# Earlier choice pieces, one-hot groups spread over pairs 29 to 61, sixteen of them wholly on DVE, and the dense PSUM setting ahead of the last pair

## The chip, the cores and the metric

The kernel runs on one NeuronCore of a Trainium2 chip: TensorE (PE in the profile, PEld its weight loads), VectorE (DVE), ScalarE (ACT), GpSimd (POOL) and SyncE (SP), and 16 DMA engines. The metric is the device time of one execution in microseconds, lower is better.

## What is computed

Two transformer blocks in a row on 512 tokens of width 1024. Only the last part of the second block is touched by the change, the product-key experts:

```python
q = (xf @ w_pq).reshape(n_tok, P_HEADS, 2, P_DHALF)
s = jnp.einsum('thpd,phkd->thpk', q, sub_keys)
top_s, top_i = lax.top_k(s, P_TOPK)
cand_s = (top_s[:, :, 0, :, None] + top_s[:, :, 1, None, :]).reshape(n_tok, P_HEADS, P_TOPK * P_TOPK)
cand_i = (top_i[:, :, 0, :, None] * N_KEYS + top_i[:, :, 1, None, :]).reshape(n_tok, P_HEADS, P_TOPK * P_TOPK)
best_s, pos = lax.top_k(cand_s, P_TOPK)
idx = jnp.take_along_axis(cand_i, pos, axis=-1)
gate = jax.nn.softmax(best_s.astype(jnp.float32), axis=-1).astype(x.dtype)
...
u = expert_u[it]
h = jax.nn.gelu(jnp.einsum('td,tkd->tk', xt, u), approximate=False)
v = expert_v[it]
return jnp.einsum('tk,tkd->td', gt * h, v)
```

Each token picks 16 of 16384 experts for each of 8 heads, so 128 rows of two tables (together 8 KB a row), with a gate for each. The result is added to the residual and normalised.

## The kernel before

The 512 tokens are four tiles of 128. Tiles 0 and 3 fetch their expert rows with gathers (an indirect DMA of 128 rows, 1 MB, issued by POOL at L3034, one for each of 128 choices). Tiles 1 and 2 (`DENSE`) pass through all 16384 experts instead, in 128 dense steps of 128 experts, with a gate that is zero for experts not chosen.

**The gathered stage** is a loop over 64 pairs of choices of tile 0, which every engine runs through in its own order. In a pair, DVE takes two dot products of gathered rows with the tokens (`dot`, L2850). ACT takes their gelu (L2174), the gate times it (L2177) and a diagonal matrix from it (L2181). PE adds diagonal times the value rows into PSUM banks 0 and 1 (the value products, L1443), which frees the row buffer and lets POOL issue a later gather. There are eight row buffers, and six from choice 112 on, because `h_all`, which holds two of them, is fetched back at pair 58 (`H_BACK_AT`).

Between the dots DVE works through the **choice pieces**: one piece is 32 choices of a token tile (16 in the first two), in 12 steps (`best`, L2769 to L2832), which make the expert indices and gates. `TOP_AT` tells which step stands in which pair, from the first pair of each piece and a table `SLOTS`. Step 9 (one-hot of positions, L2809 and L2815) is the longest. Step 10 waits for ACT's exponential of the gates (`gate_exp`, L2077), which ACT issues at the end of the pair with step 8 (`GATE_AT`). PE makes the scores of a piece at `SCORES_AT`, a pair or two ahead.

In the same pairs the **gates of the dense tiles** are made, 4 tokens at a time in 64 groups q (`HOT_AT` tells in which pair). First the indices and gates of a dense tile are transposed by PE and copied by ACT (`turn_choice` and `take_choice`, L2107, at `CHOICE_AT`); groups 0 to 31 use the first tile's, 32 to 63 the second's. For a group, DVE builds a one-hot row set with the gate in it (`hot_rows`, L2860, four tensor_scalar instructions), ACT a one-hot column set (`hot_columns`, four absolute differences at L2118 and a relu at L2120). PE multiplies the two one pair later (`dense_gates`, L1349) and ACT copies the product to a staging buffer (`take_gates`, L2131). Three buffers and three PSUM banks go round: DVE and ACT wait for the product of group q-3, PE for its copy. After four groups SP writes a block of 1 MB to `gate_rows` in HBM (L607); there are 16 blocks.

**The way into the dense stage.** SP's queue, behind the last block, holds the dense chunks 4 to 7 (L591, 0.5 MB each) and the first gate batch, read back from `gate_rows` in pieces of 512 bytes (L597). DVE's first dense product (L2933) waits for that read, for `d_gelu` and for `resid`. PE, behind the last group, zeroes the PSUM banks of the dense tiles (L1455, `zero_row`) and adds the residual (L1329), and runs the first dense layer. ACT and DVE finish tile 0 (`finish`, L2100, `scale_out`, L2843), then PE sets tile 3's residual, which gives `resid`.

All of this is an order written out by hand; there is no scheduler.

Of the kernel before, what the change touches and what calls it, by code (L numbers as in the profile page):

```python
# [28 lines left out]
ALU = mybir.AluOpType  # L29
# [94 lines left out]
def build(nc, xT, weights, params, beta_alpha_w, consts, toeplitz, sinks, keys, final_norm, experts, dense_u, out):  # L124

    with ExitStack() as ctx:
# [344 lines left out]
        SCORES_AT = {2: 2, 6: 3, 11: 4, 15: 5, 20: 6, 24: 7, 29: 8, 33: 9, 37: 10, 41: 11, 45: 12, 53: 13}  # L471
# [5 lines left out]
        SLOTS = ((0, 0), (0, 1), (0, 1), (1, 0), (1, 1), (1, 1), (2, 0), (2, 1), (2, 1), (3, 1), (4, 1), (4, 1))  # L477
        TOP_AT = {}
        for _p, _first in ((1, 0), (2, 4), (3, 8), (4, 12), (5, 17), (6, 21), (7, 25), (8, 30), (9, 34), (10, 38), (11, 42), (12, 46),
                           (13, 55)):  # L480
            for _i, (_pair, _slot) in enumerate(SLOTS):
                TOP_AT.setdefault((_first + _pair, _slot), []).append((_p, _i))
        GATE_AT = {pair: _p for (pair, _), _steps in TOP_AT.items() for _p, _i in _steps if _i == 8}
        CHOICE_AT = {30: 0, 51: 1}
        HOT_AT = {}
        for _q in range(DN // 4):
            HOT_AT.setdefault(31 + _q * 20 // 32 if _q < 32 else 52 + (_q - 32) * 12 // 32, []).append(_q)
        HOT_BANK = (2, 3, 5)
        SCORES_IN = {3: 14, 30: 15, 60: 16}
# [142 lines left out]
        def _(pe):  # L632
# [708 lines left out]
            def dense_gates(q):  # L1341
# [3 lines left out]
                pe.wait_ge(s["hot_col"], q + 1)  # L1345
# [77 lines left out]
            for pair in range(PHASE1):  # L1423
                for q in HOT_AT.get(pair - 1, ()):
                    dense_gates(q)
                if pair == RESIDUAL_AT:
                    pe.wait_ge(h_moved, 64)
                    residual(0, 0)
                if pair in HALF_AT:
                    query_half(EARLY + HALF_AT[pair] // 2, HALF_AT[pair] % 2)  # L1430
# [19 lines left out]
            pe.wait_ge(s["gate_taken"], DN // 4)  # L1450
            pe.wait_ge(s["tok_out"], 4 + len(DENSE))
            for t in DENSE:
                pe.wait_ge(s["x_set"], 3)
                for half in range(2):
                    mm(ps[:, Y_BANK[t] + half, :], zero_row, ident[0:1, :].unsqueeze(1).to_broadcast([1, 4, P]), start=True, stop=False)  # L1455
                residual(t, Y_BANK[t], range(4))
# [13 lines left out]
        def _(act):  # L1470
# [698 lines left out]
            for pair in range(PHASE1):  # L2169
# [21 lines left out]
                for q in HOT_AT.get(pair, ()):  # L2191
                    hot_columns(q)
# [40 lines left out]
        def _(dve):  # L2233
# [619 lines left out]
            def hot_rows(q):  # L2853
# [3 lines left out]
                if q >= 3:  # L2857
                    dve.wait_ge(s["gate_mm"], q - 2)
                for i in range(4):
                    last = v.tensor_scalar(a[:, i, :], iota, rows_[:, i:i + 1], gate_of[:, i:i + 1], ALU.is_equal, ALU.mult)  # L2860
# [320 lines left out]
```

## Time and profile before

| | |
|---|---|
| three runs | 2857.33 us median (2855.63 to 2861.54) |
| profiled execution | 2855.93 us, span 2854.1 us |
| mean granted TensorE clock | 0.979 |
| gathered stage (first dot to the landing of the first gate batch) | 1608.8 to 2091.2 us |
| busy over the span: PE, DVE, ACT, POOL | 94%, 68%, 50%, 29% |

The busy shares are means over stages that have different limits. In the gathered stage DVE and ACT are far busier than their means, and the DMA engines move some 340 GB/s against 205 over the whole span. A wait is read from what released the waiting engine; a busy engine that nobody waits for costs nothing.

### The profile page before, as it was taken

How to read it: one execution, taken by the hardware profiler on the slowest of the kernel's cores; microseconds unless marked ns; L12 is line 12 of the kernel's file. 1: busy time of each engine (PE TensorE's matmuls, PEld its weight loads, DVE VectorE, ACT ScalarE, POOL GpSimd, SP SyncE). 2: the span in 40 equal slices, each digit the busy share in tenths (PEclk: the TensorE clock that was granted, in tenths of full speed). 3: DMA queues.
4: the chain of work that ended last, by engine and by line, in shares of the span. 5: the costliest groups of instructions: out<-in, count | busy, mean ns of one | idle time of the engine just before them, and what ended most of it. 6: DMA issues, size and time to landing. Idle time of an engine off the chain costs nothing.

```text
span 2854.1 us, 39605 instructions
## 1 busy us (share of the span) xinstructions
PE 2673.1 (94%) x14380; PEld 2157.7 (76%) x14380; DVE 1944.5 (68%) x3490; ACT 1436.0 (50%) x2734; POOL 827.0 (29%) x462
## 2 busy tenths in 40 slices
PE   7998999999898999999899998788798989999998
PEld 5776688887677988889788655345487979989997
DVE  3166444412688431459526799999679999999998
ACT  4255422223577453345634433689955555555555
POOL 3211344443000014443144433223212323222321
PEclk9999999999999999999999999989999999999999
DMA  4211233332421023321233799889889999999996
GB/s 150 60 35 49 68 98 98 96 104 89 176 89 45 23 68 96 97 80 47 89 96 125 298 350 363 331 330 364 315 322 338 400 357 371 387 349 387 408 394 250
DMA packets 155071, 584.44 MB, mean 205 GB/s; under 512 B 16960, under 2 KB 51200, under 8 KB 119184
## 3 DMA queue, kind: packets, MB, share of 16 engines
q1 hardware_dynamic: 103872, 282.62, 28.5%
q0 software_dynamic: 36864, 268.45, 24.3%
q10 hardware_dynamic: 14160, 31.04, 3.0%
q8 instruction: 108, 1.77, 0.2%
q14 instruction: 67, 0.55, 0.1%
HBM read 556.82 MB, written 25.25 MB: 204 GB/s over the span
## 4 chain that ended last, share of the span: by engine, by line
PE 67%; DVE 20%; issue 6%; ACT 5%; DMA 1%; POOL 0%; ACTq 0%; DVEq 0%; SPq 0%; PEldq 0%; PEld 0%; POOLq 0%
PE ps L663 18%; PE ps L664 18%; PE ps L665 18%; DVE arena L2850 3%; PE ps L1443 2%; DVE arena L2874 2%; DVE slot_r L2912 1%; DVE ring_r L2912 1%; PE ps L817 1%; DVE w_hi_f L2860 1%; PE ps L1057 1%; DVE h_all L2850 1%; PE ps L1349 1%; PE ps L1087 1%; PE ps L1071 1%
## 5 line engine op out<-in xcount | busy, mean ns | idle before, releaser
L2962 POOL TENSOR_TENSOR ring_r<-ring,w_hi 128x1024 fp32r<-128x1024 f32 x171 | 416.4, 2435 | 1034.3 <-ACT w_hi L1486 917.5
L663 PE MATMUL ps<-hi_r,w_hi 128*128 128x512 f32 (+1 forms) x1640 | 602.4, 367 | 28.8 <-DVE low_r L2377 7.0
L665 PE MATMUL ps<-hi_r,ring_r 128*128 128x512 f32 (+1 forms) x1608 | 574.9, 358 | 0.0
L664 PE MATMUL ps<-slot_r,w_hi 128*128 128x512 f32 (+1 forms) x1416 | 499.1, 352 | 0.0
L3034 POOL DMA_INDIRECT arena<-in_experts,arena x190 | 273.0, 1437 | 622.5 <-DVE arena L2874 421.6
L1486 ACT ACTIVATE w_hi<-ring 128x1024 fp32r<-128x1024 f32 x171 | 180.7, 1057 | 417.5 <-PE ps L665 411.2
L663 PEld LDWEIGHTS ps<-hi_r,w_hi 128*128 128x128 f32 x1640 | 312.8, 191 | 93.6 <-issue 30.4
L665 PEld LDWEIGHTS ps<-hi_r,ring_r 128*128 128x128 f32 x1608 | 307.2, 191 | 44.1
L664 PEld LDWEIGHTS ps<-slot_r,w_hi 128*128 128x128 f32 x1416 | 270.5, 191 | 41.7 <-issue 6.5
L664 PE MATMUL ps<-slot_r,h_r 128*128 128x256 f32 (+1 forms) x764 | 245.8, 322 | 0.0
L1443 PE MATMUL ps<-arena 128*128 128x512 f32 x336 | 164.6, 632 | 25.5 <-ACT arena L2181 25.5
L663 PE MATMUL ps<-hi_r,h_r 128*128 128x256 f32 x504 | 144.7, 287 | 11.3 <-DVE slot_r L2912 7.8
L664 PEld LDWEIGHTS ps<-slot_r,h_r 128*128 128x128 f32 x764 | 147.0, 192 | 9.7
L665 PE MATMUL ps<-hi_r,slot_r 128*128 128x256 f32 x504 | 144.0, 286 | 0.0
L1443 PEld LDWEIGHTS ps<-arena 128*128 128x128 f32 x336 | 65.9, 202 | 102.6 <-issue 72.2
L664 PE MATMUL ps<-low_r,w_hi 128*128 128x512 f32 x352 | 137.7, 391 | 0.0
L2874 DVE SCALAR_TENSOR_TENSOR arena<-arena,coef 128x1024 f32<-128x1024 f32 x106 | 135.4, 1277 | 0.0
L2850 DVE SCALAR_TENSOR_TENSOR arena<-arena 128x1024 f32<-128x1024 f32 x106 | 129.0, 1217 | 0.0
L1713 ACT ACTIVATE w_hi<-ring 128x1024 fp32r<-128x1024 f32 x40 | 42.5, 1062 | 164.2 <-PE ps L665 164.2
L2218 ACT ACTIVATE h_r<-h_all 128x256 fp32r<-128x256 f32 x128 | 53.0, 414 | 125.6 <-DVE h_all L2933 125.0
L663 PEld LDWEIGHTS ps<-hi_r,h_r 128*128 128x128 f32 x504 | 97.8, 194 | 17.9 <-ACT gtmp L2211 9.5
L2850 DVE SCALAR_TENSOR_TENSOR arena<-arena,gtmp 128x1024 f32<-128x1024 f32 x84 | 101.3, 1220 | 7.0 <-DMA arena<-in_experts,arena 6.1
(443 smaller groups left out, 6298.3 us busy)
## 6 DMA issues: line engine op xcount, KB each, us to landing
ring<-in_weights SPq DMA_DIRECT2D x211, 512.0 KB, 3.5
ring<-in_dense_u SPq DMA_DIRECT2D x65, 512.0 KB, 7.3
arena<-in_experts SPq DMA_DIRECT2D x65, 512.0 KB, 7.8
ring<-in_experts SPq DMA_DIRECT2D x63, 512.0 KB, 8.4
arena<-in_dense_u SPq DMA_DIRECT2D x63, 512.0 KB, 9.0
gate_rows<-arena SPq DMA_DIRECT2D x16, 1024.0 KB, 5.9
arena<-gate_rows SPq DMA_DIRECT2D x16, 1024.0 KB, 12.4
h_rest<-h_all ACTq DMA_DIRECT2D x2, 2048.0 KB, 8.1
```

The costliest lines, as they stand in the source:

```text
L663: mm(out, x[0], y[0], start=start, stop=False)
L664: mm(out, x[0], y[1], start=False, stop=False)
L665: return mm(out, x[1], y[0], start=False, stop=stop)
L1443: last = mm(ps[:, half, :], diag[:, at, :], rows_[:, D + half * 512:D + half * 512 + 512], start=e == 0, stop=False)
L1486: fn(w_hi[:, n % PAIR], raw, ACT.Copy).then_inc(hi_ready, 1)
L1713: fn(w_hi[:, (c0 + j) % PAIR], ring[:, (c0 + j + 2) % RING], ACT.Copy).then_inc(hi_ready, 1)
L2218: fn(a_parts[n % 3][:, 0:2, :], a_full[n % 2].rearrange("p (a b) -> p a b", b=P), ACT.Copy).then_inc(s["a_hi"], 1)
L2850: return v.scalar_tensor_tensor(rows_[:, 0:D], rows_[:, 0:D], 1.0, h2tok[of_tile], ALU.mult, ALU.mult, accum_out=hdot[:, at:at + 1])
L2874: v.scalar_tensor_tensor(total, rows_[:, D:2 * D], coef[:, at:at + 1], so_far, ALU.mult, ALU.add).then_inc(s["v_summed"], 1)
L2912: v.tensor_tensor(d_low[c % 8], d_raw[c % 8], d_high[SPLIT_AT[c] % 4].bitcast(F32), ALU.subtract).then_inc(v_low_dve, 1)
L2962: g_.tensor_tensor(low, raw, w_hi[:, n % PAIR].bitcast(F32), ALU.subtract).then_inc(w_ready, 1)
L3034: g_.indirect_dma_start(rows_, None, experts, bass.IndirectOffsetOnAxis(ap=idxu[:, ti, col:col + 1], axis=0)).then_inc(arrived, 16)
```

## The change

The change is in the tables of the gathered stage and in three places that read them.

- Pieces 3 to 13 begin earlier (pairs 7, 11, 15, 18, 23, 26, 30, 33, 37, 40, 53 where it was 8, 12, 17, 21, 25, 30, 34, 38, 42, 46, 55), and steps 10 and 11 stand in the pair of step 9 instead of the one behind it. Scores move with them.
- The choice copies are at pairs 28 and 45 (30 and 51). The groups are two in each pair, 0 to 31 in pairs 29 to 44 and 32 to 63 in pairs 46 to 61 (before: three in two pairs or so from 31 to 50, and two or three in each pair from 52 to 63).
- For the groups 33, 35, ... 63 (`BOTH_BY_DVE`, sixteen) DVE makes the column set as well, with four tensor_scalar instructions, and ACT leaves it out.
- Zeroing and residual of the dense tiles' PSUM banks move on PE from behind the loop to pair 63, ahead of that pair's value products.

```diff
-        SCORES_AT = {2: 2, 6: 3, 11: 4, 15: 5, 20: 6, 24: 7, 29: 8, 33: 9, 37: 10, 41: 11, 45: 12, 53: 13}
+        SCORES_AT = {2: 2, 6: 3, 10: 4, 14: 5, 17: 6, 22: 7, 25: 8, 28: 9, 32: 10, 35: 11, 39: 12, 51: 13}
...
-        SLOTS = ((0, 0), (0, 1), (0, 1), (1, 0), (1, 1), (1, 1), (2, 0), (2, 1), (2, 1), (3, 1), (4, 1), (4, 1))
+        SLOTS = ((0, 0), (0, 1), (0, 1), (1, 0), (1, 1), (1, 1), (2, 0), (2, 1), (2, 1), (3, 1), (3, 1), (3, 1))
...
-        CHOICE_AT = {30: 0, 51: 1}
+        CHOICE_AT = {28: 0, 45: 1}
         HOT_AT = {}
         for _q in range(DN // 4):
-            HOT_AT.setdefault(31 + _q * 20 // 32 if _q < 32 else 52 + (_q - 32) * 12 // 32, []).append(_q)
+            HOT_AT.setdefault(29 + _q // 2 if _q < 32 else 46 + (_q - 32) // 2, []).append(_q)
         HOT_BANK = (2, 3, 5)
+        BOTH_BY_DVE = range(33, DN // 4, 2)
+        COLUMNS_TO = [sum(m not in BOTH_BY_DVE for m in range(_q + 1)) for _q in range(DN // 4)]
+        Y_SET_AT = 63
...
                 pe.wait_ge(s["hot_row"], q + 1)
-                pe.wait_ge(s["hot_col"], q + 1)
+                if q not in BOTH_BY_DVE:
+                    pe.wait_ge(s["hot_col"], COLUMNS_TO[q])
...
+                if pair == Y_SET_AT:
+                    pe.wait_ge(s["gate_taken"], DN // 4)
+                    pe.wait_ge(s["tok_out"], 4 + len(DENSE))
+                    pe.wait_ge(s["x_set"], 3)
+                    for t in DENSE:
+                        for half in range(2):
+                            mm(ps[:, Y_BANK[t] + half, :], zero_row, ident[0:1, :].unsqueeze(1).to_broadcast([1, 4, P]),
+                               start=True, stop=False)
+                        residual(t, Y_BANK[t], range(4))
...
+                if q in BOTH_BY_DVE:
+                    for i in range(4):
+                        v.tensor_scalar(b[:, i, :], iota, cols[:, i:i + 1], None, ALU.is_equal)
```

On ACT, before, from the second choice copy (L2107, pair 51) to the gelu (L2174) of pair 53; L2131 is a gate copy, L2118 and L2120 a column set:

```order
L2131 ACTIVATE arena<-ps 128x4x128
L2107 ACTIVATE n_all<-ps 128x3x128
L2174 ACTIVATE hgel<-hdot 128x2
L2177 ACTIVATE coef<-arena,hgel 128x1 x2
L2181 ACTIVATE arena<-con,coef 128x128 x2
L2118 ACTIVATE arena<-con,n_all 128x128 x4
L2120 ACTIVATE arena<-arena,con 128x512
L2118 ACTIVATE w_hi_f<-con,n_all 128x128 x4
L2120 ACTIVATE w_hi_f<-w_hi_f,con 128x512
L2118 ACTIVATE arena<-con,n_all 128x128 x4
L2120 ACTIVATE arena<-arena,con 128x512
L2174 ACTIVATE hgel<-hdot 128x2
```

The same stretch in the changed kernel, pairs 45 to 47, where the lines are L2137, L2113, L2180, L2183, L2187, L2124 and L2126:

```order
L2137 ACTIVATE arena<-ps 128x4x128 x2
L2113 ACTIVATE n_all<-ps 128x3x128
L2180 ACTIVATE hgel<-hdot 128x2
L2183 ACTIVATE coef<-arena,hgel 128x1 x2
L2187 ACTIVATE arena<-con,coef 128x128 x2
L2124 ACTIVATE arena<-con,n_all 128x128 x4
L2126 ACTIVATE arena<-arena,con 128x512
L2180 ACTIVATE hgel<-hdot 128x2
```

Behind the choice ACT makes one column set in a pair, where it made three, and the choice copy stands six pairs earlier.

On DVE, before, from the dots of pair 61 to the start of the dense stage (L2860 row sets, four instructions a group; L2850 dots; L2912 and L2843 belong to the dense stage and to tile 0's scaling):

```order
L2850 SCALAR_TENSOR_TENSOR con,hdot<-con,gtmp 128x1024
L2850 SCALAR_TENSOR_TENSOR arena,hdot<-arena,gtmp 128x1024
L2860 TENSOR_SCALAR w_hi_f<-con,n_all 128x128 x12
L2850 SCALAR_TENSOR_TENSOR arena,hdot<-arena,gtmp 128x1024 x2
L2860 TENSOR_SCALAR w_hi_f<-con,n_all 128x128 x12
L2850 SCALAR_TENSOR_TENSOR arena,hdot<-arena,gtmp 128x1024 x2
L2860 TENSOR_SCALAR w_hi_f<-con,n_all 128x128 x8
L2912 TENSOR_TENSOR ring_r<-ring,w_hi 128x1024 x2
L2843 SCALAR_TENSOR_TENSOR arena<-ps,small,vnew 128x1024
```

Changed, from the dots of pair 61 (L2857) on; L2870 is the row set, L2868 the column set that DVE makes:

```order
L2857 SCALAR_TENSOR_TENSOR con,hdot<-con,gtmp 128x1024
L2857 SCALAR_TENSOR_TENSOR arena,hdot<-arena,gtmp 128x1024
L2870 TENSOR_SCALAR w_hi_f<-con,n_all 128x128 x4
L2868 TENSOR_SCALAR w_hi_f<-con,n_all 128x128 x4
L2870 TENSOR_SCALAR w_hi_f<-con,n_all 128x128 x4
L2857 SCALAR_TENSOR_TENSOR arena,hdot<-arena,gtmp 128x1024 x4
L2922 TENSOR_TENSOR ring_r<-ring,w_hi 128x1024 x2
L2850 SCALAR_TENSOR_TENSOR arena<-ps,small,vnew 128x1024
```

The dots of pairs 62 and 63 have no one-hot work behind them any more; pair 61 has two row sets and a column set.

On PE, before, from the value products of pair 63 (L1443) to the first dense layer (L663); L1349 are the products of two groups, L1455 the zeroing, L1329 the residual:

```order
L1443 MATMUL ps<-arena 128x512 x4
L1329 MATMUL ps<-con,h_all 128x128 x2
L1349 MATMUL ps<-w_hi_f,arena 128x128 x4
L1349 MATMUL ps<-w_hi_f 128x128 x4
L1455 MATMUL ps<-con,arena 128x512 x2
L1329 MATMUL ps<-con,h_all 128x128 x8
L1455 MATMUL ps<-con,arena 128x512 x2
L1329 MATMUL ps<-con,h_all 128x128 x8
L663 MATMUL ps<-hi_r,w_hi 128x256
```

Changed, from the value products of pair 62 (L1456) on; L1439 is the zeroing, L1332 the residual:

```order
L1456 MATMUL ps<-arena 128x512 x4
L1439 MATMUL ps<-con,arena 128x512 x2
L1332 MATMUL ps<-con,h_all 128x128 x8
L1439 MATMUL ps<-con,arena 128x512 x2
L1332 MATMUL ps<-con,h_all 128x128 x8
L1456 MATMUL ps<-arena 128x512 x4
L1332 MATMUL ps<-con,h_all 128x128 x2
L666 MATMUL ps<-hi_r,w_hi 128x256
```

The setting stands between the value products of pairs 62 and 63.

## Rows read from the trace of the kernel before

**Rows 1.** Chain of waits, 1900 to 2100 us: start, length, what (us).

```profile
1900.47 2.05 DVE w_hi_f L2860 x8
...
1964.04 0.91 PE ps L1349 x8
...
2056.36 3.44 PE ps L1443 x8
...
2073.21 6.08 DMA gate_rows<-arena
2081.38 9.79 DMA arena<-gate_rows
```

**Rows 2.** The dots' line: durations min/median/max in ns, first and last start.

```profile
L2850 DVE SCALAR_TENSOR_TENSOR arena<-arena,gtmp x84: 1200/1221/1242, 1608.8 to 2057.3; 128x1024 f32<-128x1024 f32 x84
```

**Rows 3.** DVE by line, 1608 to 2060 us: count, busy, mean ns, idle before it.

```profile
L2860 DVE TENSOR_SCALAR w_hi_f<-con,n_all 128x128 f32<-128x128 f32 x248 | 67.3, 346 | 20.8 <-PE ps L1349 19.3 <-ACT n_all L2107 0.9
```

**Rows 4.** ACT in order of time: start, length, line, operation; pair 62 of 64.

```profile
2053.70 0.19 ACT L2174 ACTIVATE hgel<-hdot 128x2 f32<-128x2 f32 x1
...
2054.89 2.83 ACT L2131 ACTIVATE arena<-ps 128x512 f32<-128x512 f32 x3
2057.51 1.23 ACT L2118 ACTIVATE arena<-con,n_all 128x128 f32<-128x128 f32 x4
...
2063.26 0.19 ACT L2174 ACTIVATE hgel<-hdot 128x2 f32<-128x2 f32 x1
```

**Rows 5.** DVE in order of time, pairs 36 to 38: the steps of a piece.

```profile
1850.11 0.09 DVE L2795 MATCH_VALUE_LOAD arena<-arena,con 128x8 f32 x1
...
1852.74 2.14 DVE L2860 TENSOR_SCALAR w_hi_f<-con,n_all 128x128 f32<-128x128 f32 x8
1854.80 1.22 DVE L2850 SCALAR_TENSOR_TENSOR arena<-arena,gtmp 128x1024 f32<-128x1024 f32 x1
...
1857.09 0.18 DVE L2805 TENSOR_SCALAR arena<-arena 128x32 uint32<-128x32 uint32 x1
...
1860.41 2.14 DVE L2860 TENSOR_SCALAR w_hi_f<-con,n_all 128x128 f32<-128x128 f32 x8
...
1865.68 0.18 DVE L2820 TENSOR_REDUCE gsum<-arena 128x2 f32<-128x32 f32 x1
...
1867.51 0.09 DVE L2772 MATCH_VALUE_LOAD arena<-arena,ps 128x8 f32 x1
```

**Rows 6.** ACT in order of time, pair 36: the gates' exponential between two table loads.

```profile
1856.25 1.28 ACT L2077 ACT_TABLE_LOAD   x1
...
1859.17 0.20 ACT L2174 ACTIVATE hgel<-hdot 128x2 f32<-128x2 f32 x1
```

**Rows 7.** ACT by line, 1608 to 2075 us: the choice copies.

```profile
L2107 ACT ACTIVATE n_all<-ps 128x384 f32<-128x384 f32 x2 | 1.0, 486 | 0.0
```

**Rows 8.** All engines in order of time: dense PSUM setting and finish of tile 0.

```profile
2073.23 1.98 PE L1455 MATMUL ps<-con,arena 1*128 1x512 f32 x4 [1.11 <-ACT arena L2131]
...
2074.99 1.28 ACT L1528 ACT_TABLE_LOAD   x1
...
2075.14 2.66 PE L1329 MATMUL ps<-con,h_all 128*128 128x128 f32 x16
...
2077.99 1.28 DVE L2843 SCALAR_TENSOR_TENSOR arena<-ps,small,vnew 128x1024 f32<-128x1024 f32 x1 [1.57 <-ACT small L2102]
```

**Rows 9.** By stretch: length, busy us of PE, PEld, DVE, ACT, POOL; clock, DMA share, GB/s.

```profile
1970.00:1990.00 20.00, 17.03 (x85) 10.91 (x84) 15.98 (x57) 19.71 (x50) 7.79 (x6) 1.00 1.01 422
1990.00:2000.00 10.00, 8.88 (x39) 6.00 (x40) 8.66 (x33) 9.84 (x28) 0.00 (x0) 0.83 0.87 368
2080.00:2090.00 10.00, 10.00 (x55) 8.56 (x54) 0.00 (x0) 0.38 (x1) 0.00 (x0) 0.67 1.00 309
```

**Rows 10.** POOL in order of time: one issue of a gather.

```profile
1853.61 1.06 POOL L3034 DMA_INDIRECT arena<-in_experts,arena  x1 [2.61 <-PE ps L1443]
```

**Rows 11.** PE in order of time: value products at a low clock.

```profile
1991.88 4.90 PE L1443 MATMUL ps<-h_all,arena 128*128 128x512 f32 x8
```

More of the change, by code:

```diff
@@ L476, in build @@
         STEPS = 12
-        SLOTS = ((0, 0), (0, 1), (0, 1), (1, 0), (1, 1), (1, 1), (2, 0), (2, 1), (2, 1), (3, 1), (4, 1), (4, 1))
+        SLOTS = ((0, 0), (0, 1), (0, 1), (1, 0), (1, 1), (1, 1), (2, 0), (2, 1), (2, 1), (3, 1), (3, 1), (3, 1))
         TOP_AT = {}
-        for _p, _first in ((1, 0), (2, 4), (3, 8), (4, 12), (5, 17), (6, 21), (7, 25), (8, 30), (9, 34), (10, 38), (11, 42), (12, 46),
-                           (13, 55)):
+        for _p, _first in ((1, 0), (2, 4), (3, 7), (4, 11), (5, 15), (6, 18), (7, 23), (8, 26), (9, 30), (10, 33), (11, 37), (12, 40),
+                           (13, 53)):
             for _i, (_pair, _slot) in enumerate(SLOTS):
@@ L1448, in _ @@
                 dense_gates(q)
[L1450 to L1456, printed above, removed]
             for n in range(STEPS_D + 2):
@@ L2191, in _ @@
                 for q in HOT_AT.get(pair, ()):
-                    hot_columns(q)
+                    if q not in BOTH_BY_DVE:
+                        hot_columns(q)
                 if pair == X_HI_AT:
```

## The prediction

> **What bounds the kernel now.** I read the chain of waits first, from 1900 us to the start of the dense stage [rows 1]. Until about 1945 us it is DVE back to back; then ACT and the one-hot groups are on it; it ends with two transfers, the last gate block written out (2073.21, 6.08 us) and the first gate batch read back (2081.38, 9.79 us). The dense stage starts when that read lands, at 2091.2 us. Nothing in the change touches work before the first dot product (1608.8 us, [rows 2]) or the dense steps, so the question is whether 2091.2 moves.
>
> Next, why the end of the gathered stage is slow. DVE sat idle 20.8 us ahead of its one-hot rows [rows 3]. ACT tells why [rows 4]: from one gelu (2053.70) to the next (2063.26) is 9.56 us with no gap, 1.2 us of gelu and diagonals, 2.6 us for three gate copies (0.87 each), 5.75 us for three column sets (1.92 each). ACT was full in pairs 52 to 63, and the last gate copy ended at 2073.2, where the last write starts [rows 1], 14.7 us behind DVE's last dot (started 2057.3, done 2058.5, [rows 2]).
>
> **The change: DVE.** Its costs are read as distances between starts [rows 5]: two dots 2.29 us, eight one-hot rows 2.06 (1.03 a group), steps 7 and 8 2.63, step 9 3.32, steps 10 and 11 1.83. No row shows a column set built by DVE. Nearest is a row set, the same instruction with one operation more: 1.03 us a group. From below, a tensor_scalar of 32 elements is still 0.18 us long [rows 5], 11.5 us for 64; from above, each set meets the mean wait of a row set, 20.8 us over 62 groups, 21.9 us for 16. I take 16.5 us. All pieces, dots and row sets stay, only earlier, so for the last dot of pair 63: 2058.5 - 20.8 (waits gone) + 16.5 + 2.1 (two groups that stood behind that dot now stand ahead) = 2056.3.
>
> One wait is new: the second choice copy, at pair 45, now comes behind a row of full ACT pairs. Count from the dot of pair 42. ACT: pair 42 with a gate exponential 9.6 us (1.2 + 1.7 + 3.8, and 2.9 for two table loads and the exponential [rows 6]), pairs 43 and 44 6.7 each, pair 45 up to the copy 3.4 (the copy is 0.49 [rows 7]): 26.5. DVE reaches the first row set behind the choice after 7.0 + 9.5 + 4.4 + 2.3 = 23.2 (pair 42's steps 7 and 8, two groups and the next dots; pair 43 with steps 9 to 11; pair 44; pair 45). Wait: about 3.5 us, between 0 and 6. The last dot is then at **2059.8**, 1.3 us later than before. Step 10 now follows step 9 in one pair and needs ACT's exponential; in pairs 29 to 44 ACT is done 2 to 3 us ahead by the same sums, so I cost it at nothing; if that cover goes, it is a rival below.
>
> **The change: ACT and PE.** In pairs 46 to 61 a pair is 5.4 us on DVE (2.29 + 3 x 1.03), 4.8 on ACT (1.2 + 1.7 + 1.9), and on PE 3.4 for the value products plus two one-hot products of 0.9, 5.3 [rows 1]. Three engines in balance, so DVE still sets the pace if PE keeps its clock. The groups end at pair 61, so the last gate copy follows pair 62's dots (2057.5) by about 3 us: **2060.7 instead of 2073.2**. That is the gain, 12.5 us. Costed at nothing: earlier pieces (the same DVE work in another order, and PE's scores keep a pair's lead), and the earlier gate blocks on SP's queue, whose writes wait only on gate copies.
>
> **What is late next, on PE.** The zeroing of the four dense PSUM banks and the residual now stand ahead of pair 63's value products, behind the wait for the last gate copy; queued behind it are those products, the finish of token tile 0 and through it the residual of tile 3, on which dense step 0 waits. Pair 62's products end near 2057.5 + 1.8 (one-hot) + 2.0 (tile 0's residual, 12 of the 16 blocks that take 2.7 [rows 8]) + 3.4 = 2064.7; the setting is 2 x 4.6 us [rows 8]; then products 3.4 and a last block 0.6, ACT's table load to the end of DVE's scaling 4.3, tile 3's residual 2.7 [rows 8]: 2064.7 + 9.2 + 4.0 + 4.3 + 2.7 = **2084.9**. By engines alone the dense stage starts 6.3 us earlier.
>
> **What is late next, on the DMA engines.** This is the term that decides. With the engines saturated they move 422 GB/s (share 1.01, [rows 9]), so a gather of 1.05 MB takes 2.5 us. A pair of 5.4 us asks for two gathers and half a gate block, 6.2 us. Row buffers give four pairs of lead up to pair 58 and only three after it, and pair 58 also fetches 2.1 MB back into h_all. Before, these pairs lasted 8 to 10 us and the DMA engines had gaps. Pairs 53 to 56, with piece 13, last 8 to 11 us on DVE and drain the queue; from pair 57 on it is never empty. Its dots end at 2059.8 - 2.3 - 5 x 5.4 = 2030.5; the first gather released by it starts moving 4.0 us later (gelu and diagonals 1.2, half the products 1.7, the issue 1.1 [rows 10]): 2034.5. To be moved before the first gate batch is in: 14 gathers 34.8 us, three gate blocks 7.5, the 2.1 MB 5.0, then four chunks and the read itself as before, 2079.3 to 2091.2, 11.9 [rows 1]. Sum 59.2, so 2093.7. Pair 63's two gathers (5.0) come into the queue while the read is under way; before they had landed by then. Behind the read the start is 2088.7, ahead of it 2093.7. No row shows the two together; I take the middle, **2091.2**. The 12.5 us won at the last gate copy go back to transfers that no longer lie in ACT's shadow.
>
> The Trainium skill (DMA: Bandwidth & Descriptors, section Where 436 GB/s comes from) puts the limit for transfers from HBM at about 358 GB/s; this trace moves 422 GB/s over 20 us, so the measurement decides. By that page the 47.3 us of gathers and blocks would be 55.8 and the time 2864, a slower rival worth no more than 0.02 against that row.
>
> A gather issued at 1853.61 in the middle of DVE's one-hot rows took 1.06 us [rows 5, 10]. The Trainium skill (SBUF — State Buffer, section Who interferes with whom) says that a tensor_scalar in its two-port mode locks GpSimd out for the whole instruction, which speaks against giving DVE 64 more of them; the row does not show it. By that rule an issue could wait 1 us more and the time be some 1 us longer, no more, as only the first of the transfers above would feel it.
>
> **Rivals.** *Faster:* the queue isn't always full from pair 57 on, or the read isn't held by the last gathers, and the PE path above ends last: 2084.9, so 2850. For it: the saturated stretch moved its 422 GB/s without a gap, and the queues were served side by side. Against: the sum of bytes. *Slower, PE's clock:* at 1991.88 the same value products took 4.90 us instead of 3.4 [rows 11], with the granted clock at 0.83 in that stretch [rows 9]. Were that the rule in pairs 47 to 52, each lasts 6.7 us, 6 x 1.3 = 7.8 us before pair 57: 2864. It decides from products of about 4.6 us on. Against: PE is nearly always busy there, and had idled before the slow ones. *Slower, the exponential:* if step 10 waits in each of the four pieces 9 to 12 for up to the 2.9 us of ACT's exponential, 11.6 us: 2868. *Slower, the rate:* the mix of three queues moves only 309 GB/s, as at 2080 to 2090 [rows 9], where the share was 1.00 too: 47.3 becomes 64.6, 2873; that stretch held the read in small pieces, so it says little. That the change doesn't do what it says has little room: the order shows groups and setting where the diff puts them.
>
> **How the numbers follow.** The profiled execution took 2855.93 us, span 2854.1; the median of the runs is 2857.33, 0.05% more. 2091.2 against 2091.2 changes nothing: 2855.9, said as 2856. Chances: no change 0.54 (own range 2852 to 2862); faster 0.28; PE's clock 0.10; the exponential 0.04; the rate 0.04. A measurement here can tell about 0.2%, 5.7 us. Low end: the PE path with the choice wait gone, 2850 - 4 = 2846; high end: PE's clock with the read behind the last gathers and the bound of the choice wait taken in part, 2867. Below and above lie about 0.08 each.
>
> **What would show it.** Right: ACT idle before its gelus in pairs 46 to 61 and DVE's wait before one-hot rows down from 20.8 us to a few, the largest at the choice; last gate copy near 2061; DMA share at 1.0 from about 2034 on, DVE waiting for gathered rows in pairs 59 to 63, and 25 to 33 us from the last gate copy to the read's landing, where it was 18. Wrong: the landing below 2086 or above 2097, pairs 47 to 52 far from 5.4 us, or DVE waiting at step 10.

## The result, and the profile after

The changed kernel is slower: 2868.20 us median (2862.87 to 2873.29, 11 runs) beside 2861.54 us for the kernel before in the same sessions (2855.63 to 2864.78, 11 runs), ratio **1.0025**, 95% interval [1.0016, 1.0035], some 7 us. No difference was forecast.

The profiled execution of the changed kernel lasted 2868.34 us, span 2866.5, which is 12.4 us above the profiled execution of before. Half of that isn't the change's: the first gather was issued at 1607.24 us where before had 1601.12, and up to there the two kernels do the same work. (Over the 14 kernels profiled here, all the same up to that point, it lies between 1598.3 and 1608.5.) From here on times are therefore also given from the first gather issue, with a plus sign. The dense stage starts, with DVE's first step in it, at +490.1 before and at +496.2 after: **6.1 us later**, which agrees with the ratio. From there to the end it is 762.9 and 763.1 us.

First the chain of waits after, from pair 58 to the dense stage (start, length, what); it answers to [rows 1]:

```profile
2043.88 34.13 DMA h_all<-h_rest
2078.06 2.93 PE ps L1332 x12
2080.99 4.17 PE ps L1456 x8
2085.16 1.91 PE ps L1439 x4
...
2092.94 3.44 PE ps L1456 x8
...
2096.85 1.28 ACT L1534
2098.14 1.12 ACT n_all L2106 x2
2099.85 1.29 DVE arena L2850
2101.19 2.07 PE ps L1332 x16
```

There is no gate block and no gate batch in it. The first row is the fetch of 2.1 MB back into h_all that ACT issues in pair 58: 34.13 us long. On it waits tile 0's residual (L1332), which stands ahead of pair 62's value products; and behind that, in PE's order, stands all that PE has left: the products of pair 62, the setting, the products of pair 63, tile 0's finish (ACT L1534, DVE L2850) and tile 3's residual. Before, the same fetch had landed at 2042.9, and the residual that waits for it started 12.1 us later:

```profile
2055.02 1.34 PE ps L1329 x12
```

PE's waits between 2040 and 2079 us (engine, line, whom for, total, times, longest):

```profile
PE ps L1332 <- DMA h_all<-h_rest: 9.0, 1, 9.0
PE ps L1456 <- ACT arena L2187: 4.5, 1, 4.5
```

Next DVE's groups from 1607 to 2076 us, which answer to [rows 2, 3] (count, busy us, mean ns, idle before them):

```profile
L2857 DVE SCALAR_TENSOR_TENSOR arena<-arena,gtmp 128x1024 f32<-128x1024 f32 x84 | 101.7, 1220 | 18.5 <-DMA arena<-in_experts,arena 17.7
L2870 DVE TENSOR_SCALAR w_hi_f<-con,n_all 128x128 f32<-128x128 f32 x256 | 71.5, 355 | 3.9 <-ACT n_all L2113 3.6
...
L2868 DVE TENSOR_SCALAR arena<-con,n_all 128x128 f32<-128x128 f32 x40 | 8.8, 284 | 0.1
...
L2868 DVE TENSOR_SCALAR w_hi_f<-con,n_all 128x128 f32<-128x128 f32 x24 | 5.3, 285 | 0.2 <-PE ps L1353 0.2
```

The wait ahead of the one-hot rows is down from 20.8 to 3.9 us, nearly all of it the one wait for the second choice. The 64 column instructions cost 14.1 us. What is new is the first row: DVE waited 17.7 us for gathered rows, where before had 6.1 in that row.

ACT in the last pairs, where before had three gate copies and three column sets without a gap [rows 4] (in brackets: idle before, and for whom):

```profile
2060.82 0.20 ACT L2180 ACTIVATE hgel<-hdot 128x2 f32<-128x2 f32 x1 [5.56 <-DVE arena L2857]
...
2068.82 0.20 ACT L2180 ACTIVATE hgel<-hdot 128x2 f32<-128x2 f32 x1 [3.11 <-DVE arena L2857]
...
2070.02 1.90 ACT L2137 ACTIVATE arena<-ps 128x512 f32<-128x512 f32 x2
2075.27 0.20 ACT L2180 ACTIVATE hgel<-hdot 128x2 f32<-128x2 f32 x1 [3.36 <-DVE arena L2857]
```

ACT is no longer full; it waits for dots that wait for rows. And by stretches, which answer to [rows 9] (busy us of PE, PEld, DVE, ACT, POOL; granted clock, DMA share, GB/s):

```profile
1970.00:1990.00 20.00, 19.94 (x101) 12.92 (x100) 19.86 (x63) 18.29 (x45) 7.95 (x8) 1.00 1.01 412
1990.00:2000.00 10.00, 10.00 (x47) 6.19 (x46) 9.10 (x30) 7.41 (x21) 2.98 (x3) 1.00 1.00 423
2050.00:2070.00 20.00, 14.55 (x65) 9.11 (x64) 11.06 (x34) 10.86 (x30) 6.74 (x5) 0.91 1.02 422
```

In the last row the DMA engines are full at 422 GB/s and DVE is busy 11 of 20 us. In the last pairs the bound has moved from ACT to the transfers.

Why the fetch took 34 us is seen in the DMA queues while it was under way, 2044 to 2078 us after (packets, MB, share of the 16 engines' time):

```profile
DMA packets 2672, 14.07 MB, mean 414 GB/s; under 512 B 188, under 2 KB 188, under 8 KB 1212
...
q0 software_dynamic: 1242, 9.03, 64.9%
q1 hardware_dynamic: 387, 2.91, 20.3%
q10 hardware_dynamic: 1040, 2.10, 15.9%
```

and before, 2027.2 to 2042.9 us:

```profile
q0 software_dynamic: 531, 3.83, 59.1%
q10 hardware_dynamic: 1040, 2.10, 34.6%
q1 hardware_dynamic: 66, 0.54, 8.2%
```

q0 carries the gathers, q1 SP's transfers, q10 the fetch. In both the engines are full (414 and 412 GB/s), but after, the fetch gets 15.9% of them instead of 34.6%. Most of what it lost went to SP's gate blocks (20.3% instead of 8.2%), the rest to the gathers, which also had more queued: from issue to landing they took 16.0 us in the median, before 8.7. Its packets are of 2.0 KB, the gathers' of 7.3, SP's of 7.5. The Trainium skill (DMA: Bandwidth & Descriptors, section Queues, rings and completion order) says that an engine takes turns between the queues it has work for, a packet from each. By that rule, as an estimate, the fetch gets 2.0 of 9.3 KB beside the gathers alone (24 us for 2.1 MB at 414 GB/s) and 2.0 of 16.8 KB with gate blocks besides (43 us). The trace's 34.1 us lies between; but before, the fetch took 15.7 us, less than the first estimate, so the rule alone doesn't give both times. That its small packets are what held the fetch back is argued, not shown: no run changes their size.

### The profile page after: what moved, and what is told of

The parts are those of the page before. It is cut to its first block, busy times and chain, and to the rows that moved or that the text cites. A ratio compares the mean times of both kernels' runs of the same rounds, so it can differ in the third digit from the quotient of the medians.

```text
span 2866.5 us, 39582 instructions
## 1 busy us (share of the span) xinstructions
PE 2674.6 (93%) x14380; PEld 2159.8 (75%) x14380; DVE 1959.3 (68%) x3554; ACT 1407.1 (49%) x2654; POOL 837.5 (29%) x462
## 4 chain that ended last, share of the span: by engine, by line
PE 67%; DVE 21%; issue 6%; ACT 4%; DMA 2%; POOL 0%; ACTq 0%; DVEq 0%; PEldq 0%; PEld 0%; POOLq 0%
PE ps L666 18%; PE ps L667 18%; PE ps L668 18%; DVE arena L2857 3%; PE ps L1456 2%; DVE arena L2884 2%; DVE slot_r L2922 1%; DMA h_all<-h_rest 1%; DVE ring_r L2922 1%; DVE w_hi_f L2870 1%; PE ps L820 1%; DMA arena<-in_experts,arena 1%; PE ps L1060 1%; DVE h_all L2857 1%; PE ps L1090 1%
## 5 line engine op out<-in xcount | busy, mean ns | idle before, releaser
L3044 POOL DMA_INDIRECT arena<-in_experts,arena x190 | 281.3, 1481 | 627.9 <-DVE arena L2884 423.2
L1456 PE MATMUL ps<-arena 128*128 128x512 f32 x336 | 167.5, 642 | 27.1 <-ACT arena L2187 27.0
L1456 PEld LDWEIGHTS ps<-arena 128*128 128x128 f32 x336 | 67.4, 207 | 106.5 <-issue 73.9
L2857 DVE SCALAR_TENSOR_TENSOR arena<-arena 128x1024 f32<-128x1024 f32 x106 | 129.4, 1221 | 0.0
L2857 DVE SCALAR_TENSOR_TENSOR arena<-arena,gtmp 128x1024 f32<-128x1024 f32 x84 | 101.7, 1220 | 18.5 <-DMA arena<-in_experts,arena 17.7
L666 PEld LDWEIGHTS ps<-hi_r,h_r 128*128 128x128 f32 x504 | 97.4, 193 | 18.5 <-ACT gtmp L2218 11.5
## 6 DMA issues: line engine op xcount, KB each, us to landing
arena<-gate_rows SPq DMA_DIRECT2D x16, 1024.0 KB, 11.5
```

The source lines that it names most:

```text
L666: mm(out, x[0], y[0], start=start, stop=False)
L1456: last = mm(ps[:, half, :], diag[:, at, :], rows_[:, D + half * 512:D + half * 512 + 512], start=e == 0, stop=False)
L2857: return v.scalar_tensor_tensor(rows_[:, 0:D], rows_[:, 0:D], 1.0, h2tok[of_tile], ALU.mult, ALU.mult, accum_out=hdot[:, at:at + 1])
L3044: g_.indirect_dma_start(rows_, None, experts, bass.IndirectOffsetOnAxis(ap=idxu[:, ti, col:col + 1], axis=0)).then_inc(arrived, 16)
```

## The experiments

The theories, as the expectations name them. A: the fetch into h_all holds PE at pair 62, and that is the loss. B: the transfers as a whole set the end; DVE's work brought forward leaves them idle for a while, and later they can't be caught up. C: the setting ahead of pair 63 costs. D, E and F are rivals for single runs. One table first, all times in us from the first gather issue; "finish" is the start of DVE's scaling of tile 0.

| kernel | last dot | last gate copy | finish | dense stage | ratio to before, 95% interval |
|---|---|---|---|---|---|
| before | 457.4 | 472.1 | 476.9 | 490.1 | 1 |
| after | 467.9 | 464.7 | 492.6 | 496.2 | 1.0025 [1.0016, 1.0035] |
| 1 h_late | 467.9 | 464.7 | 481.7 | 493.5 | 1.0021 [1.0009, 1.0033] |
| 2 y_back | 469.5 | 466.8 | 486.0 | 500.4 | 1.0034 [1.0020, 1.0047] |
| 3 b_both | 450.4 | 459.5 | 464.3 | 481.6 | 0.9974 [0.9965, 0.9983] |
| 4 no_both | 470.2 | 466.6 | 498.5 | 502.1 | 1.0044 [1.0030, 1.0058] |
| 5 h_none | 463.4 | 461.6 | 475.3 | 488.0 | 1.0009 [0.9998, 1.0020] |
| 6 front_only | 461.9 | 471.0 | 475.8 | 493.3 | 1.0026 [1.0015, 1.0038] |
| 7 b61_2 | 465.4 | 465.2 | 480.6 | 494.6 | 1.0023 [1.0013, 1.0033] |
| 8 b61_3 | 463.9 | 464.5 | 474.4 | 489.8 | 1.0025 [1.0016, 1.0035] |
| 9 front2 | 458.6 | 468.1 | 472.9 | 490.7 | 1.0000 [0.9991, 1.0009] |
| 10 b62 | 454.0 | 457.2 | 462.9 | 481.6 | 0.9966 [0.9954, 0.9978] |
| 11 b63_3 | 448.7 | 459.8 | 464.6 | 481.1 | 0.9977 [0.9964, 0.9990] |
| 12 b62_read | 453.8 | 457.8 | 463.6 | 476.0 | 0.9953 [0.9939, 0.9967] |

Each row is one profiled execution, the ratio is taken from all runs. From the dense stage's start to the end the 14 traces take between 762.6 and 768.3 us, so a gain of a few us in that column need not show in the ratio; how far a column varies between executions of one kernel no run shows.

**1. PE no longer waits for the fetch.** From the changed kernel:

```diff
-                if pair == RESIDUAL_AT:
-                    pe.wait_ge(h_moved, 64)
-                    residual(0, 0)
...
-                        residual(t, Y_BANK[t], range(4))
...
+            pe.wait_ge(h_moved, 64)
+            residual(0, 0)
             residual(0, 0, range(3, 4), stop=True).then_inc(s["y_ready"], 1)
...
+            for t in DENSE:
+                residual(t, Y_BANK[t], range(4))
```

> The changed kernel, but everything on PE that reads the block fetched back into h_all (tile 0's residual and the residuals of the dense tiles) stands behind pair 63's value products instead of ahead of pair 62's and pair 63's; the zeroing of the dense banks stays at pair 63. Theory A (the 2.1 MB fetch into h_all, 34 us long in the changed kernel, holds PE at pair 62, and PE's last 25 us all come behind it): PE no longer waits 9 us, the dense stage starts when the first gate batch has landed, 9 us earlier than in the changed kernel; ratio to the kernel before 0.9992 (0.998 to 1.000). Theory B (the transfers as a whole set the end, PE's wait only lies beside them): the batch lands as late as PE is ready, at most 2 us won, 1.002. Theory C (the setting ahead of pair 63 is what costs): no gain from this, 1.0025.

The finish came 10.9 us earlier, as A says, and the dense stage only 2.7 us; the ratio is B's 1.002 and not A's 0.9992. The next limit stood close by. In the changed kernel the first gate batch (the batch, from here on), read from 2083.10 on, was in at +490.8, only 5.4 us ahead of the dense stage:

```profile
arena<-gate_rows SPq DMA_DIRECT2D x1, 1024.0 KB, 14.9
```

Here it is in 2.7 us later still. The end of the chain here:

```profile
2063.01 10.29 DMA gate_rows<-arena
2075.39 16.35 DMA arena<-gate_rows
```

The block and the batch take 10.3 and 16.4 us, where [rows 1] has 6.1 and 9.8. A is what ended last in the changed kernel, but taken alone it is worth 2.7 us in the traces, and the two ratios (1.0025 and 1.0021) don't part; B follows right behind it.

**5. The same without the fetch at all**, so that the residuals add other rows; PE waits for the 48 counts that are left. In ACT's program:

```diff
-                if pair == H_BACK_AT:
-                    act.wait_ge(s["v_used"], SWITCH)
-                    act.dma_start(h_all[:, :, META:L], h_rest.ap()).then_inc(h_moved, 16)
```

> As the run before with PE's readers of h_all behind pair 63, but the 2.1 MB fetch into h_all is left out altogether, so the residuals add other rows: what it leaves out is that one transfer. In that run the dense stage started 493.5 us after the first gather was issued, with PE through tile 0's finish 12 us earlier and DVE waiting for the first gate batch. Theory B (from pair 57 on the transfers are a full queue, and its bytes set when the batch lands): 2.1 MB at 422 GB/s are 5.0 us, so the dense stage starts near 488.5 and the ratio to the kernel before is 1.0004, 4 to 6 us below the run before. Rival D (the batch is late because its blocks and its pieces are served slowly, whatever else is moved): no more than 1 us won, 1.002.

5.5 us, against 5.0 expected: 493.5 to 488.0; the last dot came 4.5 us earlier (467.9 to 463.4), as DVE waited 3.4 us less for gathered rows. In these two traces the transfer cost its bytes, though nobody waited for it any more. That is what B says. The ratio's interval holds B's 1.0004 and, at its edge, rival D's 1.002, so the price rests on one trace of each kernel.

**2. The setting back behind the loop.** The block `if pair == Y_SET_AT` is taken out of the loop, and the lines that the change removed stand behind it again.

> The changed kernel with the setting of the dense banks back behind the loop, where it stood before. Theory A: pair 62 still waits for the fetch, but pair 63's products no longer wait for 7.8 us of setting, which then lies beside tile 0's finish: 4 us won, ratio to the kernel before 1.001. Theory B: no change, 1.0025. Theory C: the whole 7.8 us come back, 0.9998.

Neither of the gains that were expected came: A's 1.001 and C's 0.9998 lie outside the interval, B's 1.0025 inside. By the trace the finish did come 6.7 us earlier, but the dense stage 4.2 us later. PE's rows say a part of why (start, length, line):

```profile
2085.29 1.98 PE L1459 MATMUL ps<-con,arena 1*128 1x512 f32 x4
2087.20 2.77 PE L1332 MATMUL ps<-con,h_all 128*128 128x128 f32 x16
2089.90 3.78 PE L1459 MATMUL ps<-con,arena 1*128 1x512 f32 x4
2093.61 3.78 PE L1332 MATMUL ps<-con,h_all 128*128 128x128 f32 x16
```

The granted clock was 0.50, its lower level of 1.2 GHz, from 2089.9 to 2097.0 us, so the setting took 11.7 us where the changed kernel had 7.8 at 1.00; then came 3.6 us of the first dense layer, and only then tile 3's residual, on which dense step 0 waits. The other part is the batch. Read from 2080.35 on, it took 4.9 us longer than in the changed kernel,

```profile
arena<-gate_rows SPq DMA_DIRECT2D x1, 1024.0 KB, 19.8
```

and was in at +497.7, 1.5 us behind the start of the changed kernel's dense stage. So PE's order is answerable for 2.7 of the 4.2 us at most; why the batch was so long isn't shown. C is out: the setting at pair 63 is not what costs. Whether it is a gain the two ratios alone (1.0025 and 1.0034) don't tell.

**3. Both sets by DVE, alone**, added to the kernel before; **4. taken out** of the changed kernel:

```diff
+        BOTH_BY_DVE = range(33, DN // 4, 2)
```

> The kernel before with one part of the change alone: DVE makes both one-hot sets of every second group from 33 on; choice, groups, pieces and setting stay at their pairs. ACT is relieved of 1.92 us for each of 16 groups in pairs 52 to 63, where it was full, and DVE gets 0.9 us each. Theory A: the last gate copy comes some 12 us earlier, and since pairs 52 to 63 are spread as before and the fetch into h_all isn't needed by pair 62 until later than it lands, the dense stage starts 4 to 8 us earlier than in the kernel before: ratio 0.998. Theory B: the transfers give all of it back, 1.000 to 1.002.

> The changed kernel with ACT making all column sets (no group has both sets made by DVE). In pairs 46 to 61 ACT then needs 1.2 + 1.7 + 3.8 = 6.7 us a pair, which is what these pairs took on average in the changed kernel's trace (100 us for 15 pairs), where DVE and the transfers set them. Theory A: the same time within 3 us, ratio to the kernel before 1.0015 to 1.0035, with DVE's own part smaller and PE's wait for the fetch still there. Theory B: the same, since the same bytes go through. If columns by DVE are worth the 14 us that they take off ACT: 1.005 or more.

Alone it is the best part of the change: 0.26% faster than before, last dot 7.0 us and dense stage 8.5 us earlier, in the main as A expected (4 to 8 us, 0.998); B's part of the expectation was wrong here. DVE's waits there, 1600 to 2095 us, ahead of one-hot rows (L2867) and columns (L2865), from 20.8 to 2.7 us:

```profile
DVE w_hi_f L2865 <- PE ps L1352: 1.1, 1, 1.1
DVE w_hi_f L2867 <- ACT n_all L2110: 0.7, 1, 0.7
DVE arena L2865 <- PE ps L1352: 0.5, 1, 0.5
DVE w_hi_f L2867 <- PE ps L1352: 0.4, 1, 0.4
```

Taken out of the changed kernel it costs 5.9 us by the traces, more than the 3 us that A and B allowed and less than the 14 of the third guess.

So the loss sits in the tables, the pairs at which pieces, choices and groups stand. Run 2 is run 3 with the tables of the change and nothing else; this takes the dense stage from 481.6 to 500.4, 18.8 us, and the ratio from 0.9974 to 1.0034. DVE's waits up to the last dot, for rows in the `arena` buffers and for the second choice, in run 3:

```profile
DVE arena L2854 <- DMA arena<-in_experts,arena: 6.1, 4, 3.4
DVE w_hi_f L2867 <- ACT n_all L2110: 0.7, 1, 0.7
```

and in run 2:

```profile
DVE arena L2856 <- DMA arena<-in_experts,arena: 16.9, 10, 3.5
DVE w_hi_f L2869 <- ACT n_all L2112: 3.6, 1, 3.6
```

Over all row buffers it waited 7.3 us for rows in run 3 and 19.3 in run 2. Of the 19.1 us by which the last dot is later, 12.0 are thus waits for gathered rows and 2.9 the wait for the choice; the rest is work that now stands ahead of that dot. This pair of runs is the plainest evidence for B, for it differs in no transfer, only in when the engines ask for them.

**6 and 9. The front half of the tables alone.** From run 2, with the tail at the pairs of before; run 9 besides has `41: 12, 51: 13` in SCORES_AT:

```diff
-        SCORES_AT = {2: 2, 6: 3, 10: 4, 14: 5, 17: 6, 22: 7, 25: 8, 28: 9, 32: 10, 35: 11, 39: 12, 51: 13}
+        SCORES_AT = {2: 2, 6: 3, 10: 4, 14: 5, 17: 6, 22: 7, 25: 8, 28: 9, 32: 10, 35: 11, 45: 12, 53: 13}
...
-        CHOICE_AT = {28: 0, 45: 1}
+        CHOICE_AT = {28: 0, 51: 1}
...
-            HOT_AT.setdefault(29 + _q // 2 if _q < 32 else 46 + (_q - 32) // 2, []).append(_q)
+            HOT_AT.setdefault(29 + _q // 2 if _q < 32 else 52 + (_q - 32) * 12 // 32, []).append(_q)
```

In both, pieces 12 and 13 start at pairs 46 and 55.

> One half of the change's tables alone: pieces 1 to 11, the first choice (pair 28) and groups 0 to 31 (two a pair in pairs 29 to 44) early, as in the changed kernel, with both sets by DVE from 33 on as there; piece 12, piece 13, the second choice and groups 32 to 63 at the pairs of the kernel before, dense setting behind the loop. To be held against the run with both sets by DVE alone (0.9974, last dot 450.5 us and dense stage 481.6 us after the first gather issue). Theory B (DVE's work brought forward leaves the transfers idle there, at most four pairs of rows being held, and the pairs it leaves empty are then set by the transfers, at 5 us of gathers and up to 1.2 us of gate blocks a pair): pairs 46 to 51 hold 27 us of DVE's work against 32 us of transfers, so 4 to 8 us are lost: last dot near 456, ratio 0.9985 to 1.0005. Rival E (only the squeezed tail, groups in pairs 46 to 61 with the fetch into h_all among them, costs): the same as that run, 0.9974.

> The run with only the front half of the tables early (1.0026) once more, but the scores of pieces 12 and 13 are made on PE at pairs 41 and 51 instead of 45 and 53: in that run DVE waited 11 us for PE's scores, a wait that neither kernel has and that my cut made. Theory B: without that wait DVE runs into the transfers instead, since its work for pairs 45 to 51 is less than what they take; of the 12 us that the run lost against both-sets-by-DVE alone (dense stage at 493.3 against 481.6 us after the first gather issue) 4 to 8 stay: dense stage 486 to 490, ratio 0.999 to 1.0005. Rival F (the loss was the wait for the scores): all 11 us come back, dense stage near 482, ratio 0.9975.

Run 6 was spoiled by the way it splits the tables: DVE ran ahead into the emptied pairs and waited there. The 11 us that run 9's expectation puts down to scores were 5.0 us for scores and 5.9 for one-hot products. With the scores earlier, run 9 loses 9.1 us in the dense stage's start against run 3, 0.26% in the ratios, in the range of B and not of E or F. But not all of that is B's. The last dot is 8.1 us later than in run 3. Up to it DVE waited 3.5 us more for rows (10.8 and 7.3) and 5.5 us more for one-hot products (7.1 and 1.6). Of the 7.1 us most fell in pairs 41 to 45 (DVE's wait, then the busy us of PE, PEld, DVE, ACT and POOL as above):

```profile
DVE w_hi_f L2869 <- PE ps L1353: 5.7, 4, 2.3
1920.70:1946.60 25.90, 23.88 (x105) 14.40 (x104) 20.21 (x52) 25.27 (x64) 8.21 (x8) 0.96 0.89 338
```

There the split left DVE no piece to work at, and ACT, which makes both column sets of a pair there, was full, 25.27 of 25.90 us. No expectation named this rival, and it takes the larger part of DVE's added waits; the part that is B's in run 9 is the 3.5 us. What the early tables do to the transfers is seen in the DMA share (the last number but one), from 60 to 350 us after the first gather issue and from there to the last dot, in run 3:

```profile
1666.60:1956.60 290.00, 240.04 (x823) 135.35 (x821) 284.37 (x954) 171.00 (x426) 95.68 (x84) 0.96 0.90 343
1956.60:2057.00 100.40, 85.73 (x382) 53.58 (x383) 97.44 (x327) 82.45 (x196) 32.48 (x27) 0.95 0.92 359
```

and in run 9:

```profile
1668.40:1958.40 290.00, 239.46 (x831) 136.56 (x830) 279.38 (x935) 177.40 (x437) 95.62 (x79) 0.94 0.86 324
1958.40:2066.40 108.00, 91.93 (x370) 53.50 (x369) 102.55 (x341) 76.56 (x184) 36.28 (x31) 0.94 0.95 377
```

It falls from 0.90 to 0.86 in the first stretch and is 0.95 in the second. In run 2 these are 0.83 and 0.94, in the changed kernel 0.84 and 0.96, where before had 0.90 and 0.89: 0.06 x 290 = 17 us of transfers are put off to the end. How much of the tables' 18.8 us comes from these and how much from the fuller last pairs no run separates.

**7 and 8. A shorter tail.** Run 3 with the second 32 groups in pairs 52 to 61, and besides every third group instead of every second by DVE:

```diff
-            HOT_AT.setdefault(31 + _q * 20 // 32 if _q < 32 else 52 + (_q - 32) * 12 // 32, []).append(_q)
+            HOT_AT.setdefault(31 + _q * 20 // 32 if _q < 32 else 52 + (_q - 32) * 10 // 32, []).append(_q)
```

> The kernel before with both sets by DVE for every second group from 33 on, as in the run that was 0.9974, and besides the second 32 groups in pairs 52 to 61 instead of 52 to 63. Theory B: the last gate copy moves to pair 62 and the last gate blocks are written under the last dots; the last dot is 2 us later (452.5) as two groups now stand ahead of it; the batch is read as soon as pair 63's gathers are done and the dense stage starts at 476 to 479 where it was 481.6: ratio 0.9955 to 0.9965. Theory A (PE held at pair 62 by the fetch into h_all): if that fetch, 20 us there, is over 25 us here, PE is late instead: 0.998 or more.

> The same with every third group from 33 on by DVE instead of every second: DVE makes 11 sets of columns instead of 16, 4.4 us less, and ACT 5 more of 1.92 us. In pairs 52 to 61 DVE then needs 7.9 us a pair with piece 13 in it, ACT 8.1. If DVE still sets these pairs, 2 to 4 us less than with every second, ratio 0.995; if ACT does, the same or 2 us more, 0.996 to 0.997.

B's range is missed in run 7 and both guesses in run 8. Two pairs fewer cost 13.0 and 8.2 us of the dense stage against run 3. A's condition came in run 7 (the fetch took over 25 us) and its ratio too, but PE waited only 2.8 us for the fetch, and the dense stage started when the batch landed. Nor does every third group help the ratio. (In runs 8 and 11, both with every third, the dense stage itself lasted 768 us and not 763 to 766; why isn't known.) In run 7 pair 52 holds four groups, and the gelu of pair 53 comes 11.2 us after the one before instead of 6.5. Its waits from 1600 to 2105 us:

```profile
PE ps L1352 <- ACT arena L2134: 11.2, 2, 6.2
...
DVE arena L2854 <- DMA arena<-in_experts,arena: 9.9, 6, 3.4
...
DVE w_hi_f L2865 <- PE ps L1352: 4.1, 2, 3.0
DVE arena L2865 <- PE ps L1352: 3.8, 2, 2.8
```

ACT's gate copies, PE and DVE wait for one another first, and then the last three blocks are written one behind the other in 10.6, 9.4 and 6.1 us, the fetch takes 30.6 and the batch 18.7. The last dot is 15.0 us later than in run 3; up to it DVE waited 8.1 us more for one-hot products and 3.6 us more for rows. So in run 7 the engines' waiting for one another is the larger part.

**10, 11 and 12. Better versions.** Run 10 moves run 3's second choice and groups one pair earlier, with `CHOICE_AT = {30: 0, 50: 1}`, `51 + (_q - 32) * 12 // 32` and the changed kernel's SLOTS; run 11 is run 3 with every third group by DVE; run 12 is run 10 with one line moved on SP:

```diff
+            gates_back(0)
             for c in range(4, 8):
                 dense_chunk(c)
-            gates_back(0)
```

> Both-sets-by-DVE alone (0.9974), with the second choice and the second 32 groups one pair earlier (choice at 50, groups in pairs 51 to 62, two or three a pair as before) and steps 10 and 11 of each piece one pair earlier, so that the pieces are done by then. Theory B with the tail as in the run that ended the groups at 61 (1.0023): a pair never has four groups here, so ACT keeps up; the last gate copy is some 6 us earlier, the last dot 2 us later; the last block's write lies under pair 63's gathers and lasts 8 to 10 us instead of 6: dense stage 477 to 482 against 481.6, ratio 0.996 to 0.9975. Rival: with three groups a pair for longer the fetch into h_all, DVE's rows and the writes crowd again as with the end at 61, and it is 1.000 or more.

> Both sets by DVE for every third group from 33 on (11 groups) instead of every second (16), all else as in the kernel before. DVE has 4.4 us less, ACT 9.6 us more, in pairs 52 to 63. In the run with every second DVE was without a gap and ACT 80 to 90% busy there. If DVE sets these pairs: last dot 3 to 4 us earlier, ratio 0.996 to 0.997; if ACT then does: 0.998.

> The run with groups ending at pair 62 (0.9966) with the first gate batch read back ahead of the four dense chunks 4 to 7 on SP's queue instead of behind them. In that run, and in the kernel before, the chain into the dense stage runs: last gate block landed, four chunk issues of 2.8 us, the read, 10.2 us. Theory B (the chain into the dense stage is transfers alone): the read is issued 2.8 us earlier and, with no 2.1 MB ahead of it, lasts 1 to 4 us less: dense stage 476 to 479 after the first gather issue instead of 481.6, ratio 0.995 to 0.996. Rival (chunks 4 to 7 are then late for the first dense steps): the same 0.9966, with the gain given back in steps 2 and 3.

Runs 3, 10 and 11 can't be told apart (run 11's last dot gained 1.7 us on run 3, not 3 to 4): what the last gate copy or the last dot gains, the transfers behind it take back (two blocks of 9.0 and 9.1 us in a row, then the batch in 10.2, in run 10). Run 12 takes four transfers out from ahead of the read:

```profile
2056.09 8.53 DMA gate_rows<-arena
2064.70 9.55 DMA gate_rows<-arena
2074.27 6.74 DMA arena<-gate_rows
```

The batch is in after 6.7 us, the dense stage starts at 476.0, 5.6 us earlier, as expected, and it has the lowest median of all: 2847.15 us beside 2862.07, ratio 0.9953, faster than both kernels. Its interval and run 10's overlap; that the step itself helps is read from the rows.

## Why the prediction was wrong

Times of the prediction are turned into the same count by subtracting 1601.1.

- **DVE's sum held.** Last dot forecast at +458.7; measured +467.9, of which 11.6 us are waits for rows in pairs 61 to 63. Without them +456.3, and the 2.4 us to the forecast are the column sets, 14.1 (16.5 taken, bounds 11.5 and 21.9). The wait at the second choice was 3.6 us (forecast 3.5). Pairs 47 to 51 and 58 to 60 lasted 5.1 to 5.5 us from gelu to gelu, as forecast, those with piece 13 up to 9.2.
- **The transfers' sum held, its terms less so.** The batch was forecast to land at +490.1 (the middle between 487.6 and 492.6) and was in at +490.8. But the last block had landed at +473.8, ahead of the 475.7 to 480.7 that the sum has for it, and the four chunks and the read then took 17.0 us, not 11.9. That the two differences make up for each other is luck. Run 5's trace agrees with the price of a byte.
- **The last gate copy** came at +464.7, not +459.6. It stands on ACT behind the gelu of pair 62, whose dots waited for rows. The prediction named these waits as a sign of its being right, and did not carry them into its own sum.
- **The step that failed is "What is late next, on PE."** It let pair 62's residual start at 2059.3, from the engines alone, +458.2; it started at +470.8, 12.6 us later. Of these 9.0 us are PE's wait for the fetch; the other 3.6 were lost before PE came to it, as the dots of pair 61 waited for rows. From there to the dense stage it counted 25.6 us; the trace has 25.4, with tile 0's residual and pair 62's products 1.7 us longer and the setting 1.4 us shorter than counted. So the path was right in length and wrong in its start. The fetch into h_all was counted among the transfers by its bytes, 5.0 us, but not as something that the residual waits for; before, it took 15.7 us and had landed 12.1 us ahead of the residual, and I let that hide. With the queue full, which the same prediction had from pair 57 on, it took 34.1. At that price its own sums would have come close: pair 58's dots at 2030.5 + 5.4, the fetch 4.2 us behind the gelu as in the trace, 34.1, and 25.6 of PE: 2099.8, that is +498.7 against +496.2.
- **The cause behind that** is that both limits, PE's path and the batch, depend on last pairs full of transfers. Without the wait for the fetch (run 1) the batch comes at +493.4, behind the forecast's upper end, and the kernel is still slower than before. The prediction saw those pairs full, but took it as a limit on the gain only. Runs 2 and 3 show that moving the work forward was itself the loss, 18.8 us at the dense stage, with 12.0 us of waits for rows at the last dot.
- **The signs** didn't help: the DMA share of 1.0, DVE's waits for rows and the 26.1 us from the last gate copy to the batch (25 to 33 forecast) all came as signs of being right, only the last gate copy missed its place by 5.1 us, and none of them watched PE.
- **The rivals.** None has PE's path later. The faster one lets PE's path end last, as it did, but at +483.8 and not +496.2. PE's clock: out, the value products of pairs 47 to 52 took 3.60 us each and the clock was 1.00. The exponential: out, DVE has no wait at step 10. The rate: out, 422 GB/s with three queues at work. The Trainium skill's limit of 358 GB/s (DMA: Bandwidth & Descriptors, section Where 436 GB/s comes from) was again passed by the trace. The Trainium skill's lock of GpSimd by a tensor_scalar in its two-port mode (SBUF — State Buffer, section Who interferes with whom) doesn't show: the mean issue of the 190 gathers into `arena` buffers went from 1437 to 1481 ns, and no issue is on the late chain.

## What to carry to other kernels

Price every transfer that an engine waits for twice: by its bytes in the sum of the queue, and as a wait at the place where it is waited for, with the length it has when the queues are full and not the one it had before. Where engines and transfers share a stage with few buffers between them, moving compute forward without removing any can let the transfers idle early and pile up late, as it did here; relieve the full engine where it is full (run 3) and leave the rest spread. And look what is issued ahead of the transfer that everyone waits for: putting it first (run 12) took 5.6 us off the dense stage's start in the trace, by moving one line.

## What was not expected of the hardware

The same 2.1 MB fetch, alone on its queue, took 12.9 us in run 6, 15.7 before and 34.1 in the changed kernel, and during the last two the engines moved the same, 412 and 414 GB/s: here the full rate didn't tell how soon a given transfer lands. And the setting of the dense banks ran at a granted clock of 1.00 ahead of pair 63's products and down to 0.50 behind them (run 2), though PE had stood still for 9 to 10 us shortly before in both; what decided it isn't shown.
